# A two-layer hybrid trunk: three input pairs as split products, and work moved from VectorE to ScalarE

**Trace summary.** How to read it: one execution, slowest core, us unless ns; L and a number is a source line. 1 busy time by engine, 2 the same in 40 slices (tenths; PEclk the granted TensorE clock), 3 DMA queues, 4 the chain that set the end, 5 groups by cost and what they waited for, 6 DMA issues and landing times.

```text
span 1073.2 us, 24060 instructions
## 1 busy us (share of the span) xinstructions
PE 1048.6 (98%) x10020; PEld 960.4 (89%) x10020; DVE 849.4 (79%) x1255; ACT 581.9 (54%) x894; POOL 118.9 (11%) x138
## 2 busy tenths in 40 slices
PE   7899999999999999999999999999999999999997
PEld 6789988787788999999989999778877999999997
DVE  5798998786687889987669899968667878888763
ACT  2266577622555666663455575773327466666433
POOL 0100000056002000001120000003530200000001
PEclk9999999999999999999999999999999999999999
DMA  9956455443246666668965546452515565545651
GB/s 367 351 198 230 169 177 229 184 159 140 99 175 258 213 238 214 239 232 289 317 185 199 194 165 237 158 205 73 218 61 198 196 236 196 182 175 191 227 206 40
DMA packets 42088, 215.07 MB, mean 200 GB/s; under 512 B 8336, under 2 KB 8976, under 8 KB 22672
## 3 DMA queue, kind: packets, MB, share of 16 engines
q1 hardware_dynamic: 30480, 171.85, 43.6%
q0 software_dynamic: 11520, 41.95, 11.1%
HBM read 212.21 MB, written 1.05 MB: 199 GB/s over the span
## 4 chain that ended last, share of the span: by engine, by line
PE 86%; DVE 6%; DMA 4%; ACT 2%; SPq 1%; issue 1%; POOL 0%; DVEq 0%; ACTq 0%
PE ps L1811 17%; PE ps L1809 17%; PE ps L1810 17%; PE ps L2001 6%; PE ps L2005 6%; PE ps L1999 6%; PE ps L1829 3%; PE ps L2108 2%; DMA TK<-wmod_dram 2%; DMA mring<-wmod_dram 2%; DVE macc L1122 2%; PE ps L2286 1%; PE ps L1767 1%; PE ps L2099 1%; PE ps L1956 1%
## 5 line engine op out<-in xcount | busy, mean ns | idle before, releaser
L975 ACT ACTIVATE WH<-ring 128x1024 fp32r<-128x1024 f32 x144 | 151.8, 1059 | 164.2 <-PE ps L1811 155.9
L1653 DVE TENSOR_TENSOR WLO<-ring,WH 128x1024 fp32r<-128x1024 f32 x144 | 175.3, 1232 | 67.4 <-ACT WH L975 67.4
L1811 PE MATMUL ps<-HH,WLO 128*128 128x256 f32 x736 | 208.1, 283 | 0.0
L1810 PE MATMUL ps<-HL,WH 128*128 128x256 f32 x736 | 206.6, 281 | 0.0
L1809 PE MATMUL ps<-HH,WH 128*128 128x256 f32 x736 | 205.0, 278 | 0.0
L1811 PEld LDWEIGHTS ps<-HH,WLO 128*128 128x128 f32 x736 | 138.7, 188 | 0.0
L1809 PEld LDWEIGHTS ps<-HH,WH 128*128 128x128 f32 x736 | 138.5, 188 | 0.0
L1810 PEld LDWEIGHTS ps<-HL,WH 128*128 128x128 f32 x736 | 138.0, 188 | 0.0
L573 POOL DMA_DIRECT2D mring<-wmod_dram x80 | 43.2, 540 | 757.5 <-DVE macc L1122 452.4
L1122 DVE SCALAR_TENSOR_TENSOR macc<-mring,sm,macc 128x1024 f32<-128x1024 f32 x70 | 96.5, 1379 | 18.6 <-DMA mring<-wmod_dram 16.3
L1811 PE MATMUL ps<-GH,WLO 128*128 128x256 f32 x384 | 108.3, 282 | 0.0
(11 more groups left out here) (404 smaller groups left out, 2488.5 us busy)
## 6 DMA issues: line engine op xcount, KB each, us to landing
ring<-wmain_dram SPq DMA_DIRECT2D x150, 1024.0 KB, 4.9
mring<-wmod_dram POOLq DMA_DIRECT2D x80, 512.0 KB, 5.0
G<-wmod_dram SPq DMA_DIRECT2D x3, 1024.0 KB, 9.3
R<-wmod_dram SPq DMA_DIRECT2D x2, 1024.0 KB, 18.4
TK<-wmod_dram SPq DMA_DIRECT2D x2, 1024.0 KB, 20.0
X<-x_t_dram SPq DMA_DIRECT2D x1, 1024.0 KB, 5.0
R<-wmod_dram SPq DMA_DIRECT2D x2, 512.0 KB, 12.0
y_dram<-H SPq DMA_DIRECT2D x4, 256.0 KB, 2.2
```

The source lines that it names most:

```text
L975: A(WH[:, n % 2, part], ring[:, b, part], ACT.Copy).then_inc(hi_ready, 1)
L1653: V.tensor_tensor(WLO[:, n % 2, part], ring[:, b, part], WH[:, n % 2, part].bitcast(F32), ALU.subtract).then_inc(lo_ready, 1)
L1810: MM(out, w_high[:, at], low, start=False, stop=False, skip_group_check=True)
L1811: return MM(out, w_low[:, at], high, start=False, stop=stop, skip_group_check=True)
```

**Starting point.**

| | before |
|---|---|
| median of 3 runs | 1076.56 us (1075.05 to 1077.13) |
| the profiled execution: time, and its span | 1074.97 us, 1073.2 us |
| busy: TensorE, VectorE, ScalarE | 1048.6, 849.4, 581.9 us |
| granted TensorE clock, mean | 0.998 |
| 50 to 60 us of the span: TensorE, VectorE, ScalarE busy | 10.00, 9.20, 5.85 us |
| 60 to 70 us | 10.00, 9.65, 4.89 us |
| 70 to 80 us | 10.00, 9.79, 7.95 us |
| 80 to 90 us | 10.00, 9.93, 3.44 us |
| 110 to 140 us | 30.00, 29.72, 15.13 us |
| low part of half a pair on VectorE, mean | 1.22 us |
| high part of half a pair on ScalarE, mean | 1.05 us |
| ScalarE, one 128x256 tile out of a bank (4 in a row took 1.57 us) | 0.39 us |
| VectorE, first two steps of a token shift of four tiles (the difference and the first column) | 1.21 and 0.17 us |

**Reference program.**

```python
def token_shift_mix(z, mu):                       # z_t + (z_{t-1} - z_t) * mu
    prev = jnp.pad(z, ((0, 0), (1, 0), (0, 0)))[:, :-1]
    return z + (prev - z) * mu
...
h = rmsnorm(x, norm1_g[l]) * (1 + sc1) + sh1      # x: 256 positions x 1024
z = h @ w_cat
ya = rglru_branch(z[..., O_LX:O_LY], ...)         # begins with a causal conv of width 4
yb = diff_attention(z[..., O_Q:O_K], ...)         # cos, sin of positions * inv_freq
# rwkv7_mix, on its columns of z
z = token_shift_mix(z, mu)
r, k, v = z[..., :W], z[..., W:2 * W], z[..., 2 * W:3 * W]
log_w = -jax.nn.softplus(-(w0 + jnp.tanh(wd) @ w2)) - 0.5      # wd, ad, gd: the LoRA columns of z
a = jax.nn.sigmoid(a0 + ad @ a2)
g = jax.nn.sigmoid(gd) @ g2
kk = (k * k_k)                                    # per head, divided by its norm
k = k * (1 + (a - 1) * k_a)
```

**Modification.**

- Layer 0 begins its split products with pair 4 instead of pair 7, so ScalarE makes three more pairs of high parts and VectorE three more pairs of low parts, and the high and low parts of the input are made earlier.
- The high part of the input lies where the LoRA weights of layer 0 lay. These now lie in `R`, and their load waits for a block of modulation weights that `R` held.
- `shift` was a difference, a first column and a multiply-add for each tile. Now ScalarE writes `z * (1 - mu)` from the bank beside the evacuation (`evac_shared`), and VectorE adds `z_{t-1} * mu` in one multiply-add for each tile. Both layers.
- ScalarE makes `k * k_k`, its square (from `k`, tile by tile), `1 + (a - 1) * k_a` and the first tap of the convolution. Both layers.
- In layer 0 the angles of the rotary embedding (18 VectorE instructions) move from behind pair 0's shift to behind the scans and the product that ends `K_`, ahead of the shift of `V_`. The small derived values that followed them (`derived_late`) move further, to just ahead of the rotary step. The exponentials, logarithm and sines on ScalarE move behind the high part of pair 10.

```diff
-    return 1 if l else LR
+    return 1 if l else 4
 
 def lora_weights(l, a, n):
 
-    return (R[:, 8:12, :].rearrange("p a b -> p (a b)") if l else SW)[:, a:a + n]
+    return R[:, 8:12, :].rearrange("p a b -> p (a b)")[:, a:a + n]
 ...
+            sp.wait_ge(mod_used, added(9))
             sp.dma_start(lora_weights(l, WL, 1024), small[l, :, 0:1024]).then_inc(s_sw, 16)
 ...
+    def evac_shared(l, k, z, own):
+
+        g = PAIRS * l + k
+        act.wait_ge(pair_done, g + 1)
+        A(z, duo(g % 4), ACT.Identity)
+        for m in range(2):
+            i = A(own[:, m, :], duo(g % 4)[:, m, :], ACT.Identity, scale=sm[:, REST + 14 * l + 2 * k + m:REST + 14 * l + 2 * k + m + 1])
+        i.then_inc(bank_free[g % 4], 1)
 ...
+        def conv_begun(k):
+
+            g = PAIRS * l + LR + k
+            act.wait_ge(pair_done, g + 1)
+            A(ZX[:, 2 * k:2 * k + 2, :], duo(g % 4), ACT.Identity)
+            for m in range(2):
+                j = 2 * k + m
+                i = A(XC[:, j, :], duo(g % 4)[:, m, :], ACT.Identity, scale=col(l, "cw", 12 + j), bias=col(l, "cb", j))
+            i.then_inc(bank_free[g % 4], 1)
 ...
         def next_high(k):
 
-            if l:
+            if k + 2 >= split_from(l):
                 half_pairs_high(2 * (k + 2 - LR), 2 * (k + 3 - LR))
 ...
+        if l == 0:
+            input_high()
+            act.wait_ge(pair_done, 2)
+            act.wait_ge(cw_ready, 1)
+            for k in range(2):
+                for m in range(2):
+                    at = 2 * k + m
+                    A(G[:, at, :], duo(k)[:, m, :], ACT.Identity, bias=sm[:, CSH + at:CSH + at + 1])
+                    own = YA[:, m, :] if k == 0 else K_[:, m, :]
+                    i = A(own, duo(k)[:, m, :], ACT.Identity, scale=sm[:, REST + at:REST + at + 1], bias=sm[:, CSR + at:CSR + at + 1])
+                i.then_inc(bank_free[k], 1)
 ...
-        next_high(2)
+        evac_shared(l, 2, G[:, 4:6, :], K_[:, 2:4, :])
+        if l:
+            next_high(2)
         act.wait_ge(lora_z, 2 * l + 2)
         A(YA[0:64, 0, :], YA[0:64, 0, :], ACT.Tanh).then_inc(lora_t, 1)
         A(YA[:, 1, :], YA[:, 1, :], ACT.Tanh, scale=0.5).then_inc(lora_t, 1)
         act.wait_ge(lora_t, 3 * l + 2)
         A(YA[:, 1, :], YA[:, 1, :], ACT.Copy, scale=0.5, bias=0.5).then_inc(lora_t, 1)
-        evac(l, 3, G[:, 6:8, :])
+        if l == 0:
+            next_high(2)
+        evac_shared(l, 3, G[:, 6:8, :], R_[:, 0:2, :])
         next_high(3)
-        if l == 0:
-            act.wait_ge(pre_dve, 3)
-            A(sm[:, 24:28], sm[:, 24:28], ACT.Exp).then_inc(pre_act, 1)
-            A(sm[:, 40:48], sm[:, 40:48], ACT.Exp, scale=-1.0).then_inc(pre_act, 1)
-            act.wait_ge(pre_act, 3)
-            A(sm[:, 48:56], sm[:, 40:48], ACT.Ln, bias=sm[:, ONE1:ONE1 + 1]).then_inc(pre_act, 1)
-            act.wait_ge(pre_dve, 5)
-            A(SIN[:, :], RT[:, :], ACT.Sin).then_inc(pre_act, 1)
-            A(COS[:, :], YB[:, 1, :], ACT.Sin).then_inc(pre_act, 1)
-
-        base = 10 * l
         for i, (dst, h) in enumerate(((LD, 0), (AB, 4))):
             act.wait_ge(lora_mm, 3 * l + i + 1)
             for j in range(4):
                 A(dst[:, j, :], duo(4 + 2 * i + j // 2)[:, j % 2, :], ACT.Tanh, scale=0.5,
                   bias=PH[:, l, h + j:h + j + 1]).then_inc(lora_act, 1)
-        evac(l, 4, G[:, 8:10, :])
+        act.wait_ge(lora_act, 14 * l + 8)
+        for j in range(4):
+            A(BON[:, j, :], AB[:, j, :], ACT.Identity, scale=sm[:, HKA + 4 * l + j:HKA + 4 * l + j + 1],
+              bias=sm[:, OKA + 4 * l + j:OKA + 4 * l + j + 1]).then_inc(lora_act, 1)
+        evac_shared(l, 4, G[:, 8:10, :], R_[:, 2:4, :])
         next_high(4)
-        evac(l, 5, G[:, 10:12, :])
+        if l:
+            act.wait_ge(vf_moved, 1)
+        evac_shared(l, 5, G[:, 10:12, :], V_[:, 0:2, :])
+        act.wait_ge(kk_raw, 4 * l + 4)
+        for j in range(4):
+            A(KK[:, j, :], K_[:, j, :], ACT.Copy, scale=col(l, "kk", j))
+            i = A(E[:, j, :], K_[:, j, :], ACT.Square, scale=col(l, "kk", j))
+        i.then_inc(kk_sq, 1)
         act.wait_ge(lora_mm, 3 * l + 3)
         for b in range(2):
             A(GG[:, 2 * b:2 * b + 2, :], duo(4 + b), ACT.Copy).then_inc(lora_act, 1)
-        if l == 0:
-            input_high()
-            half_pairs_high(0, 4)
-        else:
-            next_high(5)
-        evac(l, 6, G[:, 12:14, :])
+        next_high(5)
+        evac_shared(l, 6, G[:, 12:14, :], V_[:, 2:4, :])
+        next_high(6)
         if l:
-            next_high(6)
             act.wait_ge(zv_up, 6)
             for j in range(4):
                 A(LRI[:, j, :], duo(6 + j // 2)[:, j % 2, :], ACT.Tanh, scale=0.5,
                   bias=PH[:, l, 8 + j:9 + j]).then_inc(zv_up, 1)
-        evac(l, LR, ZX[:, 0:2, :])
+        conv_begun(0)
         half_pairs_high(4, 6)
-        act.wait_ge(kk_raw, 4 * l + 4)
-        A(E[:, :, :], KK[:, :, :], ACT.Square).then_inc(kk_sq, 1)
-        evac(l, LR + 1, ZX[:, 2:4, :])
+        conv_begun(1)
         half_pairs_high(6, 8)
+        if l == 0:
+            act.wait_ge(pre_dve, 3)
+            A(sm[:, DRV:DRV + 4], sm[:, DRV:DRV + 4], ACT.Exp).then_inc(pre_act, 1)
+            A(sm[:, DRV + 4:DRV + 12], sm[:, DRV + 4:DRV + 12], ACT.Exp, scale=-1.0).then_inc(pre_act, 1)
+            act.wait_ge(pre_act, 3)
+            A(sm[:, DRV + 12:DRV + 20], sm[:, DRV + 4:DRV + 12], ACT.Ln, bias=sm[:, ONE1:ONE1 + 1]).then_inc(pre_act, 1)
+            act.wait_ge(pre_dve, 5)
+            A(SIN[:, :], RT[:, :], ACT.Sin).then_inc(pre_act, 1)
+            A(COS[:, :], YB[:, 1, :], ACT.Sin).then_inc(pre_act, 1)
 ...
+    def angles():
+
         ang, k1, red = YB[:, 2, :], YB[:, 3, :], RT[:, :]
         V.tensor_copy(YB[:, 1, :], YB[:, 0, :].bitcast(I32)).then_inc(step, tick(n_step))
 ...
+    def derived_late():
+
         dve.wait_ge(pre_act, 4)
 ...
     def shift(src, dst, n, l, mu, out=None):
 
-        V.tensor_tensor(dst[:, :, 1:S], src[:, :, 0:S - 1], src[:, :, 1:S], ALU.subtract).then_inc(step, tick(n_step))
-        V.tensor_scalar(dst[:, :, 0:1], src[:, :, 0:1], -1.0, None, ALU.mult).then_inc(step, tick(n_step))
-        after()
         for j in range(n):
-            i = V.scalar_tensor_tensor(dst[:, j, :], dst[:, j, :], col(l, "mu", mu + j), src[:, j, :], ALU.mult, ALU.add)
+            i = V.scalar_tensor_tensor(dst[:, j, 1:S], src[:, j, 0:S - 1], col(l, "mu", mu + j), dst[:, j, 1:S], ALU.mult, ALU.add)
             if out is None:
 ...
         early_low(3)
         if l == 0:
             derived()
+            early_low(4)
+            input_low()
+            early_low(5)
         for k in (1, 2):
             g = PAIRS * l + k
             dve.wait_ge(bank_free[g % 4], EMPTIED[g][g % 4] + 1)
-        shift(G[:, 2:6, :], K_, 4, l, 2)
-        early_low(4)
-        after()
-        for j in range(4):
-            V.tensor_scalar(KK[:, j, :], K_[:, j, :], col(l, "kk", j), None, ALU.mult).then_inc(kk_raw, 1)
+        shift(G[:, 2:6, :], K_, 4, l, 2, kk_raw)
         if l:
+            early_low(4)
             V.tensor_copy(VF, V_).then_inc(vf_moved, 1)
-        early_low(5)
-        dve.wait_ge(lora_act, 10 * l + 8)
+            early_low(5)
+        else:
+            early_low(6)
+        dve.wait_ge(lora_act, 14 * l + 12)
         V.tensor_scalar(AB[:, :, :], AB[:, :, :], 0.5, 0.5, ALU.mult, ALU.add).then_inc(step, tick(n_step))
         V.tensor_scalar(LD, LD, -0.5 * EM05, -0.5 * EM05, ALU.mult, ALU.add).then_inc(step, tick(n_step))
         after()
         ...
         for k in (3, 4):
             g = PAIRS * l + k
             dve.wait_ge(bank_free[g % 4], EMPTIED[g][g % 4] + 1)
-        early_low(6)
+        if l:
+            early_low(6)
+        else:
+            early_low(7)
         shift(G[:, 6:10, :], R_, 4, l, 6)
         if l:
             mod_beside(2)
-        early_low(7)
+            early_low(7)
+        else:
+            half_pairs_low(2, 4)
         after()
 
         cum4 = CUM.rearrange("p j (c t) -> p (j c) t", t=CH)
         ...
 
         if l:
             half_pairs_low(2, 4)
-        for j in range(4):
-            V.tensor_scalar(BON[:, j, :], AB[:, j, :], -1.0, col(l, "ka", j), ALU.add, ALU.mult).then_inc(step, tick(n_step))
+        dve.wait_ge(kk_sq, l + 1)
+        V.tensor_tensor(K_, BON[:, :, :], K_, ALU.mult).then_inc(step, tick(n_step))
         after()
-        V.scalar_tensor_tensor(K_, BON[:, :, :], 1.0, K_, ALU.add, ALU.mult).then_inc(step, tick(n_step))
-        after()
 
         if l == 0:
-            half_pairs_low(0, 2)
-            input_low()
-            half_pairs_low(2, 4)
+            angles()
 ...
         for k in (LR, LR + 1):
             g = PAIRS * l + k
             dve.wait_ge(bank_free[g % 4], EMPTIED[g][g % 4] + 1)
-        for j in range(4):
-            V.tensor_scalar(XC[:, j, :], ZX[:, j, :], col(l, "cw", 12 + j), col(l, "cb", j), ALU.mult, ALU.add).then_inc(step, tick(n_step))
 ...
```

(73 more changed lines are left out.)

1 line of the change is left out of this document (removed).

**Outcome.** The kernel now needs 1.0% more time.

| | before | after |
|---|---|---|
| median | 1075.22 us, 5 runs (1075.05 to 1077.13) | 1086.35 us, 5 runs (1085.76 to 1088.38) |
| ratio to before | | 1.010, 95% interval 1.0087 to 1.0113 |
| span of the profiled execution | 1073.2 us | 1084.6 us |
| TensorE busy | 1048.6 us | 1048.7 us |
| VectorE busy, ScalarE busy | 849.4, 581.9 us | 839.9, 608.8 us |

The kernel is 1.0% slower, about 11 us, and the spans differ by 11.4 us. VectorE has 9.5 us less to do over the whole span and ScalarE 26.9 us more.

A forecast was written before the change was run, and what follows sets the result against it. The prediction took TensorE to bound the kernel where the change acts, VectorE close behind. It summed 1076.6 + 2 + 0.5 - 1.1 = 1078, rounded toward many small terms to 1077.5 us, range 1072 to 1081.

The forecast's parts named there:

- Three pairs in split form give back 4.0 us: Layer 0, pairs 4 to 6: split instead of plain gives back 3 x 1.35 = 4.0 us, if low parts are ready.
- Pair 9 is late because the angles stand ahead of its low part: Layer 0, pair 9: VectorE's first half comes near 94 us, TensorE could be there at 89; a loss of about 2 us.
- Behind it, half a microsecond of spare time is lost: Layer 0 behind pair 9: some spare time lost there may add half a microsecond.
- Layer 1 gains 1.1 us because VectorE has less to do: Layer 1: the lighter VectorE should remove the one wait on a low part, 1.1 us, and little else.
- The strongest way to the other side: VectorE idles less than counted, pair 9's low part is ready at 89 us, 4.0 and 1.1 us arrive: 1071.5 us.

**Why the prediction was wrong.**

The prediction was 1077.5 us, within 1072 to 1081. The measured time was 1086.35 us against 1075.22 for the kernel before.

**The main cause of the measured outcome.** In layer 0 the angles' 6.5 us of VectorE work were moved from a stretch in which TensorE formed plain products, which need nothing from VectorE, to a place directly ahead of the low part of pair 9, which TensorE waits for. TensorE stood still for 5.39 us at that low part. With the same instructions put into three stretches in which VectorE idled anyway, and ScalarE's list as long as before, that wait was gone and the kernel took 1082.0 us instead of 1086.35. So 4.3 of the 11 us are the place of the angles. That is rather too little than too much: another wait of 2.22 us took over part of what that edit freed, and the kernel before measured 1.2 us more in that series.

**Three pairs in split form give back 4.0 us.** Too large: 2.5 us arrived by pair 8. The norm sums behind it started at 87.56 us instead of 90.02. Of the rest, 0.5 us was lost because pair 4 began later (56.57 us against 56.09) and 0.6 in a wait for the low part of pair 7; some 0.4 us are not traced. The low parts of pairs 4 to 6 were ready in time, as forecast. The smaller gain did not change the time, since pair 9 waited for VectorE anyway.

**Pair 9 is late because the angles stand ahead of its low part, by about 2 us net, after 6 to 7 us of new idle time on VectorE.** Right in mechanism and nearly in size: the low part was started at 93.47 us, and pair 9 at 94.83 where it had been 91.9, 2.9 us net. The three idle stretches add up to 7.2 us, and each ends with a high part of ScalarE.

**Behind it, half a microsecond of spare time is lost.** This is the step that failed, the term of 0.5 us: from pair 9 to the start of layer 1 the lag grew from 2.9 to 8.7 us, so the term was 5.8. The prediction took its size from no row and treated what lies behind pair 9 as merely shifted. The traces show three parts.

- By the bonus sums 2.0 us are added, with TensorE's granted clock at its lower level (0.50) for 3.9 us behind the hole. With TensorE kept busy in the hole by useless matmuls the clock stayed up and those sums came 1.9 us earlier, yet the time was 1086.73 us, no less than 1086.35 as far as four runs tell, because VectorE's delayed list then held pair 11.
- Another 0.8 us are added at 133 us, where TensorE waits 0.61 us for a low part behind the late derived values, which had been moved ahead of the rotary step.
- The last 2.9 us come behind 160 us of the span, and their cause is open. All seven kernels with the split pairs lose 1.5 to 3.2 us there, wherever the moved blocks stand.

The block of logarithm, sines and table loads on ScalarE, moved ahead of the root of the norm of k, cost nothing that the trace of the kernel after shows: VectorE waited 2.03 us for the root before and after. It cost time once the angles were out of the way: then VectorE waited 4.58 us for the root and TensorE 2.22 us at pair 11. On top of the moved angles, moving this block away took the time from 1082.0 to 1080.35 us, and the late derived values in an idle stretch as well to 1079.18. That is 7.2 of the 11.1 us for the order of three blocks in layer 0 together, or 8.4 by the distances to the kernel before (2.8 us against 11.1); the last two steps are small against the scatter of the runs.

**Layer 1 gains 1.1 us because VectorE has less to do.** Wrong in sign: it lost 2.7 us by the traces, 1.9 of them in its input pairs. The one wait became three, 2.4 us in total, and a 0.4 us wait for the LoRA's tanh came. VectorE's load was not what held the low parts; the high parts were, and ScalarE's list had grown by the shares of the shift and eight tile instructions (`k * k_k` and its square) just ahead of pair 7's high part (VectorE waits 2.03 us for that high part in layer 1). With layer 1's work on both engines put back as it was, the waits were those of before, its input pairs lost nothing, and the kernel took 1084.81 us instead of 1086.35. Since that edit took back ScalarE's work and VectorE's together, the part of ScalarE alone is read from the trace and not shown by a run.

**The strongest way to the other side**, VectorE idle for less than counted and 1071.5 us, did not come near. With the three blocks out of the way and layer 1 left as changed, the kernel still took 1079.18 us, 2.8 us more than before.

What stays open: the 2.9 us behind 160 us of layer 0, of which a pause of TensorE of 0.94 us without a visible cause is a part, and 0.9 us behind layer 1's input pairs. Together they are 3.8 of the 11.4 us, and no run took them away.

**What to carry to other kernels.**

When one engine prepares operands for another in program order, a block that is moved out of slack costs what the new place has ahead of it: count the time to the next operand that the bottleneck engine waits for, on every engine's list, and do that for each block that moves, table loads included. An engine that is 90% busy may still idle because its own supplier is late; giving that supplier more work makes both late. And a faster stage shortens the time that covered the work beside it, so the gain and the loss of cover have to be taken together.

**What the runs showed of the hardware.**

- In a hole of 5.39 us in TensorE's work the granted clock fell to 0.50 (1.2 GHz) at about 91.9 us, 2.9 us before the hole ended, and it stayed there until 98.8 us. A wait of 2.22 us was followed by the lower level too: with the angles in the idle stretches the clock was at 0.50 between 106 and 108 us, after a wait for pair 11 that had only four matmuls ahead of it in the last 4 us. The Trainium skill, "TensorE: Matmul & The Clock Gate", section "What's actually happening", says that the array's default is the throttled state and that activity releases it; by that, the trace agrees. The low clock cost what the spacing of the split matmuls shows, 0.21 us from one to the next instead of 0.12.
- Keeping the clock up won 1.9 us at the bonus sums, but only 0.4 us of it was left behind the next two waits on low parts, and the median was 1086.73 us against 1086.35. In this kernel a low clock behind a hole cost little, since another engine held TensorE soon after.
- One tile out of a bank with scale and bias both per partition took 0.56 to 0.60 us on ScalarE, with the bias alone per partition 0.47 to 0.50 us; in a row they follow each other at about 0.40 us. The eight instructions for `k * k_k` and its square (128x256 tiles from SBUF) took 3.2 us, against 1.05 us for one square of the whole 128x1024 tile before; the product was then made by VectorE.
